# RMS-norm factors computed per token tile instead of for both tiles at once

**Trace summary.** How to read it: one execution, slowest core, us unless ns; L and a number is a source line. 1 busy time by engine, 2 the same in 40 slices (tenths; PEclk the granted TensorE clock), 3 DMA queues, 4 the chain that set the end, 5 groups by cost and what they waited for, 6 DMA issues and landing times.

```text
span 1019.2 us, 16247 instructions
## 1 busy us (share of the span) xinstructions
PE 1001.1 (98%) x6616; PEld 880.3 (86%) x6616; DVE 719.7 (71%) x882; ACT 491.4 (48%) x559; POOL 108.4 (11%) x83
## 2 busy tenths in 40 slices
PE   8999999999999999999999999999999999999998
PEld 7997878899999898986899999888886689999997
DVE  6868768986777678854887676687976786445664
ACT  6455654644443446341563433445556665444431
POOL 1031000001100010225000000100001301000000
PEclk9999999999999999999999999999999999999999
DMA  9984456668877782795549777885561526555541
GB/s 316 367 286 130 160 186 189 238 220 312 293 265 284 268 293 100 215 290 158 207 145 349 280 277 252 281 283 196 194 220 42 190 101 224 191 204 175 197 165 42
DMA packets 120031, 223.77 MB, mean 220 GB/s; under 512 B 6622, under 2 KB 21408, under 8 KB 119968
## 3 DMA queue, kind: packets, MB, share of 16 engines
q1 hardware_dynamic: 117584, 214.97, 61.9%
q0 software_dynamic: 2256, 7.88, 2.4%
q10 hardware_dynamic: 128, 0.03, 0.0%
HBM read 217.17 MB, written 1.05 MB: 214 GB/s over the span
## 4 chain that ended last, share of the span: by engine, by line
PE 85%; DVE 8%; issue 2%; ACT 2%; DMA 1%; POOL 1%; SPq 0%; DVEq 0%; ACTq 0%; POOLq 0%
PE ps L461 82%; DVE lo L367 1%; DMA ada_raw<-in_ada_w 1%; PE ps L1123 1%; ACT hi L356 1%; PE ps L954 1%; ACT aS L1992 1%; DVE X L925 1%; PE ps L820 1%; POOL aS L2448 1%; DVE stat L2348 1%; DMA X<-in_x 0%; DVE y_tmp L924 0%; PE ps L1726 0%; PE ps L548 0%
## 5 line engine op out<-in xcount | busy, mean ns | idle before, releaser
L367 DVE TENSOR_TENSOR lo<-raw,hi 128x2048 fp32r<-128x2048 f32 x151 | 349.1, 2319 | 215.5 <-ACT hi L356 215.1
L356 ACT ACTIVATE hi<-raw 128x2048 fp32r<-128x2048 f32 x151 | 289.0, 1914 | 299.4 <-PE ps L461 270.4
L461 PE MATMUL ps<-hTh,hi 128*128 128x256 f32 x992 | 265.7, 286 | 1.1 <-DVE lo L367 0.6
L461 PE MATMUL ps<-hTh,lo 128*128 128x256 f32 x992 | 262.4, 283 | 0.0
L461 PE MATMUL ps<-hTl,hi 128*128 128x256 f32 x992 | 261.1, 283 | 0.0
L461 PEld LDWEIGHTS ps<-hTh,hi 128*128 128x128 f32 x992 | 182.1, 192 | 4.0 <-issue 2.8
L461 PEld LDWEIGHTS ps<-hTl,hi 128*128 128x128 f32 x992 | 181.7, 192 | 1.5 <-issue 1.2
L461 PEld LDWEIGHTS ps<-hTh,lo 128*128 128x128 f32 x992 | 182.2, 192 | 0.0
L461 PE MATMUL ps<-hi,hidh 128*128 128x512 f32 (+1 forms) x424 | 164.6, 388 | 0.0
L461 PE MATMUL ps<-hi,hidl 128*128 128x512 f32 (+1 forms) x424 | 163.5, 386 | 0.0
L461 PE MATMUL ps<-lo,hidh 128*128 128x512 f32 (+1 forms) x424 | 163.4, 385 | 0.0
(11 more groups left out here) (248 smaller groups left out, 840.6 us busy)
## 6 DMA issues: line engine op xcount, KB each, us to landing
raw<-in_mlp_w SPq DMA_DIRECT2D x64, 1024.0 KB, 5.2
ada_raw<-in_ada_w SPq DMA_DIRECT2D x44, 1024.0 KB, 7.5
raw<-in_w_in SPq DMA_DIRECT2D x20, 1024.0 KB, 7.8
raw<-in_w_ff_in SPq DMA_DIRECT2D x16, 1024.0 KB, 5.3
raw<-in_w_ff_out SPq DMA_DIRECT2D x16, 1024.0 KB, 5.3
raw<-in_attn_w_qkv SPq DMA_DIRECT2D x12, 1024.0 KB, 5.6
raw<-in_conv_w_in SPq DMA_DIRECT2D x8, 1024.0 KB, 6.6
taps<-u_pad SPq DMA_DIRECT2D x64, 71.0 KB, 5.7
```

The source lines that it names most:

```text
L356: nc.scalar.activation(hi[:, slot], raw[:, slot], ACT.Copy).then_inc(hi_made, 1)
L367: nc.vector.tensor_tensor(lo[:, slot], raw[:, slot], hi[:, slot].bitcast(F32), ALU.subtract).then_inc(lo_made, 1)
L461: return nc.tensor.matmul(o, lhs, rhs, start=start, stop=False, skip_group_check=True)
```

**Timings so far.**

| | before |
|---|---|
| median of 3 runs | 1020.88 us |
| profiled execution, its own time | 1021.01 us |
| its span | 1019.2 us |
| TensorE busy | 1001.1 us (98%) |
| VectorE busy | 719.7 us (71%) |
| ScalarE busy | 491.4 us (48%) |
| chain that ended last, by engine | PE 85%, DVE 8%, issue 2%, ACT 2% |
| chain that ended last, L820 (filler) and L548 (row) | 1% and 0% |
| granted TensorE clock in 40 slices | 9 in all |
| granted TensorE clock at 196 to 208 us and 826 to 840 us | 1.00 and 1.00 |

**Computes.**

```python
def rms_norm(x, gain):
    xf = x.astype(jnp.float32)
    y = xf * lax.rsqrt(jnp.mean(xf * xf, axis=-1, keepdims=True) + RMS_EPS)
    return (y * gain.astype(jnp.float32)).astype(x.dtype)

def first_block(x, ...):            # norms 0 and 1
    h = rms_norm(x, g_mix_pre[l])
    proj = h @ w_in[l]
    ...
    x = x + rms_norm(merged @ w_out[l], g_mix_post[l])
    h = rms_norm(x, g_ff_pre[l])
    ff = jnp.square(jax.nn.relu(h @ w_ff_in[l])) @ w_ff_out[l]
    x = x + rms_norm(ff, g_ff_post[l])

def second_block(x, c, ...):        # norms 2, 3 (layer 0) and 4, 5 (layer 1)
    for i in range(DEPTH_2):
        ...
        h = rms_norm_2(x, mix_norm_g[i]) * (1.0 + sc1) + sh1
        ...
        x = x + g1 * y
        h = rms_norm_2(x, mlp_norm_g[i]) * (1.0 + sc2) + sh2
        x = x + g2 * (jnp.square(jax.nn.relu(h @ mlp_w1[i])) @ mlp_w2[i])
```

**Patch.** The Newton step is made for each tile by itself, with a helper that the post-norms already use: half of the negated mean (`half_mean_dve`, L719), then two instructions (`newton_dve`, L726 and L728). The step of tile 0 comes first, then that of tile 1, and each of them signals TensorE, which makes its half of the row on that signal. The first chunk's channel scaling (`first_scaled`, L606) moves from ahead of the Newton step to behind the second tile's. The filler matmuls between the transposes and the row become fewer.

```diff
@@ -543,8 +543,8 @@
 
         def row_of_rstd(pe, norm):
 
-            pe.wait_ge(rstd_ok, norm + 1)
             for tt in range(TT):
+                pe.wait_ge(rstd_ok, 2 * norm + tt + 1)
                 last = nc.tensor.matmul(ps[:, ROW_BANK[norm], tt * P:(tt + 1) * P],
                                         rstd_col(0, tt).broadcast_to([P, P]), ident, start=True, stop=True)
             last.then_inc(rstd_row, 1)
@@ -725,7 +725,11 @@
             dve.wait_ge(guess_ok, root + tt + 1)
             link(dve, nc.vector.scalar_tensor_tensor(out=a, in0=y, scalar=half_col(post, tt), in1=y, op0=ALU.mult,
                                                      op1=ALU.mult))
-            link(dve, nc.vector.scalar_tensor_tensor(out=y, in0=a, scalar=1.5, in1=y, op0=ALU.add, op1=ALU.mult))
+            last = nc.vector.scalar_tensor_tensor(out=y, in0=a, scalar=1.5, in1=y, op0=ALU.add, op1=ALU.mult)
+            if post:
+                link(dve, last)
+            else:
+                last.then_inc(rstd_ok, 1)
 
         def norm_act(act, norm, free, bias=None, scales=0):
 
@@ -795,20 +799,15 @@
                                                in1=PART_SS, op0=ALU.add, op1=ALU.add).then_inc(first_sums, 1)
                 dve.wait_ge(x_ver, 2 * norm)
                 square_last(dve, SEQ)
-            y, v, a = rstd_col(0, 0, TT), stat[:, 24:26], stat[:, 16:18]
             dve.wait_ge(last_square, norm + 1)
-            dve.wait_ge(first_sums, root + 2)
-            link(dve, nc.vector.tensor_tensor(v, ss_col(0, 1, 0, TT), first_col(0, 0, TT), ALU.add))
+            half_mean_dve(dve, root, 0, 0)
             scales()
+            newton_dve(dve, root, 0, 0)
+            between()
+            half_mean_dve(dve, root, 0, 1)
+            newton_dve(dve, root, 0, 1)
             if norm:
                 first_scaled(dve, norm, scale)
-            between()
-            dve.wait_ge(guess_ok, root + 2)
-            link(dve, nc.vector.tensor_tensor(a, y, y, ALU.mult))
-            link(dve, nc.vector.scalar_tensor_tensor(out=a, in0=a, scalar=-0.5, in1=v, op0=ALU.mult,
-                                                     op1=ALU.mult))
-            nc.vector.scalar_tensor_tensor(out=y, in0=a, scalar=1.5, in1=y, op0=ALU.add,
-                                           op1=ALU.mult).then_inc(rstd_ok, 1)
 
         def dve_inc(s, n=1):
 
@@ -841,7 +840,7 @@
                     x_transposes(pe, norm, early, tt)
                     pe.wait_ge(x_ver, 2 * (norm - 1) + tt + 1)
                     x_transposes(pe, norm, late, tt)
-                stay_warm(6, bank=WARM_BANK[norm])
+                stay_warm(4, bank=WARM_BANK[norm])
             else:
                 if norm == 4:
                     pe.wait_ge(ada_kept, event(ADA_TAIL[1][0]) + 2)
@@ -851,7 +850,7 @@
                             ada_sum(pe, ADA_HEAD[1][0], bank=7)
                         pe.wait_ge(done, 2 * (norm - 1) + tt + 1)
                         x_transposes(pe, norm, ks, tt)
-                stay_warm(2 if norm == 3 else 4, bank=WARM_BANK[norm])
+                stay_warm(1 if norm == 3 else 2, bank=WARM_BANK[norm])
             row_of_rstd(pe, norm)
             stay_warm(5 if norm else 6, bank=WARM_BANK[norm])
```

**Outcome.** Change in run time: -0.16%.

The changed kernel takes 1019.63 us, the median of 20 runs (1019.38 to 1021.39), where the kernel before takes 1020.85 us, also of 20 (1020.42 to 1024.87). The ratio is 0.9984, with a 95% interval of 0.9977 to 0.9990. The medians differ by 1.2 us. The ratio stands for 1.6 us (1.0 to 2.3), as the means do (1021.43 and 1019.76), since these also count the long runs, of which the kernel before had more: 4 of its 20 took over 1023 us, and none of the changed kernel did. Either way the change is within 0.3%. The profiled execution took 1019.47 us, and its span is 1017.7 us, 1.5 us shorter than before.

A forecast was written before the change was run, and what follows sets the result against it. TensorE sets the kernel's end, waiting in each norm for VectorE's serial chain. Gains of 0.24 us in norms 1 to 5 (1.2) plus 0.1 in norm 0 take 1.3 off 1020.88: 1019.6 us, range 1018.6 to 1021.2.

The forecast's parts named there:

- Its mechanism: Behind norms 1 to 5's last step, the row shrinks and the 0.48 us scaling runs beside it: multiply 0.24 us earlier.
- the one on which work releases the multiply: Norm 5: the scaling, ending near 832.72 just behind the half row, lets the multiply start near 832.75 instead of 832.99.
- The second signal comes no earlier: Norm 5: the second tile's step ends near 832.24, where the row began at 832.25 in the kernel before.
- The sum: VectorE's six column instructions: four links of 0.25 us and two last steps of 0.16, so 1.32 us.
- The half row: TensorE's row behind the second step: 0.42 us for one tile, from 0.275 and 0.145, instead of 0.71 for both.
- The scaling beside the half row: The first chunk's 0.48 us scaling runs beside tile 1's half row and ends near 832.72, just behind it.
- Five norms alike: Norms 1 to 5 each gain 0.24 us, 1.2 us together; norm 0 perhaps 0.1 us.
- The feared way to the other side: Fewer fillers idle TensorE between half rows, the clock falls: 1025 us; slower by over 0.3% had chance 0.03.
- The milder one: VectorE's six column instructions are spaced wider and the scaling behind them eats the gain: about 1021 us; no separate chance.

The follow-up runs named there:

- the first four experiments: Kernel before with only the scaling moved (1020.13 us) or only fewer fillers (1020.80); changed kernel with the scaling ahead of the steps (1021.83) or old fillers (1020.75).

**Why the prediction was right.**

The prediction was 1019.6 us in a range of 1018.6 to 1021.2, and 1019.63 us was measured. Its mechanism holds: what shrinks is the row behind the last step, and the scaling leaves the way. One step was wrong, the one on which work releases the multiply, and several sizes were off and cancelled, so that the closeness of the number is partly luck.

**The main cause.** Behind the last Newton step, TensorE has only tile 1's half of the row left to make. By the profile's modelled ends, the row is complete 0.54 us after that step, where it was 0.77. Counted from a norm's last sum of squares to VectorE's first multiply by the row, the six norms won 1.28 us together. With this one piece undone, TensorE again making the whole row behind both steps, the kernel took 1020.72 us, and those stretches kept 0.16 of the 1.28 us, most of it in norm 0, whose multiply does not wait for the row. The moved scaling makes room for this: with the steps by tile and the scaling left ahead of them, the kernel took 1021.83 us, and the stretches lost 0.93 us. Moved alone, the scaling won 0.62 us in them, nearly all in norms 1 and 2. In norm 2 that alone even did better than the whole change (0.44 us against 0.31).

**The second signal comes no earlier.** The prediction put the end of the second step at the time at which the row used to begin, 1.36 us after the last sum in norm 5. It was 1.27, and had been 1.31 before. The 0.09 us too many come from the one place where an instruction waits for nothing that is still under way: the half mean of tile 1 (L719, its negated mean square halved), which does not use tile 0's result. It started 0.08 us after tile 0's last instruction did, though that one takes 0.16 us. The sum had counted the full 0.16. The Trainium skill, "VectorE: DVE Perf Modes", section "Two Vector instructions with no wait between them", lets an instruction that is not held start before the one ahead of it has finished. The trace agrees, with 0.08 us from start to start. The sum also let the half row begin when the step ends, where TensorE's weight load began 0.05 or 0.06 us after it in both kernels; the 0.09 covers that too.

**The half row.** The sum took 0.29 us off the row, for two records that start 0.145 us apart like all four. They are not evenly spaced. In norm 5 of the kernel before, the first record took 0.38 us and the others 0.28 us each, and they started 0.21, 0.11 and 0.11 us apart. Leaving out two saved 0.22 us: the half row took 0.49 us, not the 0.42 that the estimate had. From the step's end to the complete row the gain was 0.23 us.

**The scaling beside the half row.** The prediction had it end 0.05 us behind the half row and so release the multiply. It was the other way round: the scaling started 0.08 us after the last step's record began, and ended at 831.19 in norm 5, 0.14 us before the row at 831.33. VectorE then waited 0.25 us for TensorE, so the row releases the multiply, and the scaling was not in the way. But with a scaling between the step and the multiply, the multiply started 0.11 us after the row's modelled end instead of 0.03. Those 0.08 us were not in the sum. The parts of norm 5 are then 0.04 for the step, plus 0.23 for the row, less 0.08, which is 0.19 us. Predicted were 0.29 for the row less 0.05 for the scaling behind it, 0.24 us.

**Five norms alike.** They were not: norms 1 to 5 won 0.33, 0.31, 0.15, 0.18 and 0.19 us, and norm 0 won 0.12. Norms 1 and 2 win 0.13 to 0.15 us more, since tile 0's half mean no longer waits for tile 1's first sum. Norm 3 wins less. A small sum of modulation columns stands ahead of the last step there in both kernels. Counted from the last sum, that step came 0.07 us later than in norm 5 before, and comes 0.12 us later now. The total was 1.28 us for a predicted 1.3, and that is luck in part: two norms with more than the predicted 0.24 us each made up for three with less.

**The clock.** The feared way to the other side, a fall of the granted clock because fillers are missing, did not come about. It was 1.00 in the profiled run of the changed kernel and at least 0.999 in 19 of its 20 runs, and with the fewer fillers in the old kernel the time was 1020.80 us. The milder one, instructions spaced wider and a scaling that eats the gain, came about only in the 0.08 us above: in norm 5 no two neighbours among the six instructions started more than 0.25 us apart.

**What was thought afterwards, and fell.** The first theory after the result was that the scaling's 0.48 us leaving the path made the gain, worth 1.4 us alone. It overlooked that this scaling ran during a wait for ScalarE's guess. With it moved and nothing else changed, VectorE waited 0.47 us for the guess in norm 5, and the multiply moved by 0.02 us.

Open is why the multiply starts 0.08 us later after the row when the scaling precedes it. It does so even where the scaling had ended 0.36 us before the row, in the version that makes the whole row behind both steps. The scaling and the semaphore wait behind it are the only new things ahead of the multiply, but this was argued and not tried.

**What to carry to other kernels.**

An instruction is free only as long as it fills a wait: before moving one off the path, look at what the engine would wait for in its place. Splitting a short chain by tile pays where another engine can take the first half while the second is being made, and the slack has to be given to the first tile's steps, not to independent work. Where other small work already fills the slack, as in norm 2, the joint step was the better one. At a size of a tenth of a per cent, compare stretches between fixed events in the traces, since whole times carry what a single transfer does elsewhere (0.9 us less to 1.8 us more here).

**What the runs showed of the hardware that was not expected.**

Outside the norms, the seven traces differ mainly in one stage, from norm 1's multiply to norm 2's last sum, where VectorE waits for one block of modulation weights. Against the kernel before, that stage took from 0.89 us less to 1.84 us more. Together with the norms it gives the difference of every span within 0.15 us.

VectorE's wait ended near 382 us and lasted 1.5 to 2.6 us, and TensorE stood still for up to 1.1 us at 384 to 386 us. Where VectorE waited 1.5 us, TensorE did not stand still, and the stage was 0.9 us shorter than in the kernel before. In one trace it waited 2.6 us, TensorE stood still for 1.1 us, and shortly afterwards its granted clock was at 0.50, which is the 1.2 GHz level, from 387 to 390 us; this stage was the one that took 1.8 us longer. In another trace it also waited 2.6 us, TensorE stood still for 1.0 us, and the clock stayed at 1.00. So a late landing can cost more than itself, and does not always. In the norms 1 to 5, idle times of TensorE of up to 0.94 us lowered the clock in no trace that has its record.

The long runs of the kernel before go with a lower mean clock: of the 35 runs measured with the first four experiments, the 13 above 1022 us are listed with 0.997 or 0.998, the 22 below with 0.999 or 1.00. No trace of them is kept, so whether their clock fell at the same spot is not shown.
